# Two decoder layers on one core: experts' pair in another order, eleven weight places in both layers, layer 1's scaled memory kept in HBM

## What was changed

Place 4 has its second tile in layer 0 as well, so that eleven places can be filled ahead in either layer. To free that tile, layer 1's scaled memory is made once, early in layer 0, stored in HBM, and read back into `ring` behind the last down weights of layer 0. The transfers of places 3 and 5 are cut into two halves with a semaphore of their own for the second. Within a pair, the larger expert's further block runs ahead of the smaller blocks in the second half of gate and up; its transposes go to another bank; its down product runs ahead of the smaller blocks'; and the next pair's first gather is cut in pieces between them. ScalarE and VectorE follow that order.

```diff
+        mem_later = [nc.dram_tensor(f"mem_gained_{l}", (P, 2048), F32, kind="Internal").ap() for l in range(1, DEPTH)]
+
...
         def odd_slot(s):
 
+            if s == 4:
+                return streams[:, :, :].rearrange("p s c -> p (s c)")
             return dense[:, s, :] if s < 3 else spare[:, :] if s == 3 else eslot(s)
 
-        def odd_apart(l, s):
-            return s < 4 or l == DEPTH - 1 and s == 4
+        def odd_apart(s):
+            return s < 5
 
 
...
                 def load_of(e, s, odd=False):
-                    dst, src = expert_dmas(l, e, s, odd_of(l) if odd else eslot)
-                    sp.dma_start(dst, src).then_inc(odd_loaded[s] if odd and odd_apart(l, s) else eloaded[s], 16)
+                    dst, src = expert_dmas(l, e, s, odd_slot if odd else eslot)
+                    loaded = odd_loaded[s] if odd and odd_apart(s) else eloaded[s]
+                    if s in (3, 5):
+                        late = late_down_of[l] if s == 5 else late_rows_of[l][int(odd)]
+                        sp.dma_start(dst[:, 0:2048], src[:, 0:2048]).then_inc(loaded, 16)
+                        sp.dma_start(dst[:, 2048:4096], src[:, 2048:4096]).then_inc(late, 16)
+                    else:
+                        sp.dma_start(dst, src).then_inc(loaded, 16)
 
...
                 for u in range(3, 9):
                     load_unit(u)
+                    if l == 0 and u == 3:
+                        for d, place in enumerate(mem_later):
+                            sp.wait_ge(ev("mem_later_gained"), d + 1)
+                            alone(sp)
+                            sp.dma_start(place, spare[:, 2048 * d:2048 * (d + 1)]).then_inc(s_mem_kept, 16)
+                if l == 0:
+                    sp.wait_ge(s_mem_kept, 16 * (DEPTH - 1))
+                    alone(sp)
...
                 load_of(2, 2, True)
-                ahead = int(odd_apart(l, 4))
-                if ahead:
-                    sp.wait_ge(ev("memG_ring"), l)
-                    bank_full(sp, l, "rt")
-                    alone(sp)
-                    load_of(2, 4, True)
+                bank_full(sp, l, "rt")
+                alone(sp)
+                load_of(2, 4, True)
...
                 def large_other_rows(t, odd, it):
 
-                    sp.wait_ge(efilled[3], it)
+                    sp.wait_ge(efilled[2], it)
                     alone(sp)
                     load_expert((t + 1) % PAIRS, 2, not odd)
 
 
                 def large_down(t, odd, it):
 
-                    sp.wait_ge(efilled[5], it * 2 - 1)
+                    sp.wait_ge(efilled[4], it * 2 - 1)
                     alone(sp)
-                    load_expert((t + ahead) % PAIRS, 4, odd != (ahead == 1))
+                    load_expert((t + 1) % PAIRS, 4, not odd)
 
                 def down(t, odd, it):
                     sp.wait_ge(efilled[4], it * 2 - 1)
                     alone(sp)
                     load_expert(t % PAIRS, 5, odd)
-                    if not ahead:
-                        large_down(t, odd, it)
 
                 def turn(t, odd, it, lead):
...
-                    if ahead:
-                        large_down(t, odd, it)
+                    large_down(t, odd, it)
 
...
                 down(PAIRS - 1, True, it)
-
-                sp.wait_ge(efilled[3], it + 1)
+                if l + 1 < DEPTH:
+                    sp.dma_start(memG_b, mem_later[l]).then_inc(s_mem_back, 16)
+
+                sp.wait_ge(efilled[2], it + 1)
                 alone(sp)
 
-            sp.wait_ge(ev("memG_ring"), DEPTH - 1)
...
-                    pe.wait_ge(ev("memG"), l)
+                    pe.wait_ge(s_mem_back, l * 16)
                 if l == 0:
                     turn("x", "mix", 0)
                     turn("x", "mix", 1)
                     pe.wait_ge(mem_gained, 4)
                 unit_loaded(pe, l, 0)
-                two_T("memk", unit_view(0, 8, 256), 0, xnT if l else memG_ring)
+                two_T("memk", unit_view(0, 8, 256), 0, memG_ring)
...
-                def gather(n, b):
-
-                    if b == 0:
+                def gather(n, b, d0=0, d1=4):
+
+                    if b == 0 and d0 == 0:
                         pe.wait_ge(onehot_ready, n + 1)
-                    pe.wait_ge(edrained[b], n + 1)
-                    for d in range(4 * b, 4 * b + 4):
+                    if d0 == 0:
+                        pe.wait_ge(edrained[b], n + 1)
+                    for d in range(4 * b + d0, 4 * b + d1):
...
-                    for b in range(2):
-                        pe.wait_ge(edrained[2 + b], it * 2 + 1)
-                    for half in range(2):
-                        pe.wait_ge(edrained[half], t + 2)
-                        for e in range(2):
-                            expert_loaded(pe, l, t, odd, half * 2 + e)
-                        for k in range(4 * half, 4 * half + 4):
+                    def shared(half, k0, k1):
+                        for k in range(4 * half + k0, 4 * half + k1):
                             for n in range(2):
                                 for e in range(2):
                                     at = (2 * n + e) * SLOTS
                                     w = slot_of(half * 2 + e)[:, (k % 4) * 1024 + n * 512:(k % 4) * 1024 + (n + 1) * 512]
                                     ins = mm(banks[2][at:at + SLOTS, 0:512], xg[:, k, e * SLOTS:(e + 1) * SLOTS], w,
                                              k == 0, k == 7)
-                        ins.then_inc(small_read if half == 0 else efilled[2], 1)
-                        if half == 0:
-                            gather(t, 1)
+                        return ins
+
+                    def larger_further(half):
                         for k in range(4 * half, 4 * half + 4):
                             for q in range(4):
                                 w = slot_of(half * 2)[:, (k % 4) * 1024 + q * 256:(k % 4) * 1024 + (q + 1) * 256]
                                 ins = mm(banks[3][q * SLOTS:(q + 1) * SLOTS, 0:256], xg[:, k, 2 * SLOTS:3 * SLOTS], w,
                                          k == 0, k == 7)
-                        ins.then_inc(half_read if half == 0 else efilled[3], 1)
-                    gather(t + 1, 0)
+                        return ins
+
+                    for b in range(2):
+                        pe.wait_ge(edrained[2 + b], it * 2 + 1)
+                    pe.wait_ge(edrained[0], t + 2)
+                    for e in range(2):
+                        expert_loaded(pe, l, t, odd, e)
+                    shared(0, 0, 4).then_inc(small_read, 1)
+                    gather(t, 1)
+                    larger_further(0).then_inc(half_read, 1)
+
+                    pe.wait_ge(edrained[1], t + 2)
+                    expert_loaded(pe, l, t, odd, 2)
+                    larger_further(1).then_inc(efilled[3], 1)
+                    expert_loaded(pe, l, t, odd, 3)
+                    shared(1, 0, 2)
+                    pe.wait_ge(late_rows_of[l][int(odd)], t * 8 + (8 if odd else 16))
+                    shared(1, 2, 4).then_inc(efilled[2], 1)
+
+                    gather(t + 1, 0, 0, 1)
+                    pe.wait_ge(edrained[3], it * 2 + 3)
+                    pe.wait_ge(edrained[7], it * 2 + 1)
+                    alone(pe)
+                    for c in range(4, 6):
+                        pe.transpose(banks[7][:, c * HD:(c + 1) * HD], hid[UP, c * P:(c + 1) * P], ident[UP, UP])
+                    gather(t + 1, 0, 1, 2)
 
                     pe.wait_ge(pg_ready, it + 1)
-                    pe.wait_ge(edrained[7], it * 2 + 1)
                     alone(pe)
...
                     for k in range(4):
-                        pe.transpose(banks[6][:, k * HD:(k + 1) * HD], hid[UP, k * P:(k + 1) * P], ident[UP, UP])
-                    pe.wait_ge(edrained[3], it * 2 + 3)
-                    alone(pe)
-                    for c in range(4, 6):
-                        ins = pe.transpose(banks[6][:, c * HD:(c + 1) * HD], hid[UP, c * P:(c + 1) * P], ident[UP, UP])
+                        ins = pe.transpose(banks[6][:, k * HD:(k + 1) * HD], hid[UP, k * P:(k + 1) * P], ident[UP, UP])
                     ins.then_inc(efilled[6], 1)
 
-                    pe.wait_ge(edrained[6], it * 2 + 2)
+                    pe.wait_ge(edrained[7], it * 2 + 2)
                     for b in (4, 5):
                         pe.wait_ge(edrained[b], it * 3 + 1)
-                    for e in range(2):
-                        expert_loaded(pe, l, t, odd, 4 + e)
+                    expert_loaded(pe, l, t, odd, 4)
                     for k in range(4):
+                        c = 256 + k % 2 * HD + k // 2 * SLOTS
+                        for q in range(4):
+                            w = slot_of(4)[:, k * 1024 + q * 256:k * 1024 + (q + 1) * 256]
+                            ins = mm(banks[5][q * SLOTS:(q + 1) * SLOTS, 0:256], ht_b[:, c:c + SLOTS], w,
+                                     k == 0, k == 3)
```

(62 more changed lines are left out.)

## The program it belongs to

```python
h = x                                     # (256, 1024); DEPTH = 2 layers
for l in range(DEPTH):
    h = h + token_mixing(rmsnorm(h, norm_mix[l])) @ w_out[l]
    h = h + cross_attention(rmsnorm(h, norm_cross[l]), rmsnorm(mem, norm_mem[l]), wq, wkv, wo)
    h = h + hier_moe(rmsnorm(h, norm_ffn[l]), ...)
return rmsnorm(h, norm_final)

def cross_attention(xn, mem_n, wq, wkv, wo):   # k and v come from the 256 memory tokens
    q = xn @ wq;  k, v = split(mem_n @ wkv);  return softmax(q k^T / 8) v @ wo

def hier_moe(xf, ...):                    # best of 4 groups, then the best 2 of its 8 experts
    gu = ragged_dot(xs, w_gu, sizes)      # 32 experts, each 1024 x 1024 (gate and up)
    g_, u_ = split(gu, 2)
    ys = ragged_dot(silu(g_) * u_, w_dn, sizes)   # each 512 x 1024 (down)
    return scatter_add(ys * gate)
```

## Where the time went without the edit

| | |
|---|---|
| median of 3 runs | 1341.75 us (1341.58 to 1344.03) |
| profiled execution: its own time / span | 1342.83 us / 1340.8 us |
| PE busy / PE weight loads busy | 1216.0 us (91%) / 715.5 us (53%) |
| DVE / ACT / POOL busy | 478.9 / 246.0 / 77.5 us |
| read from HBM / written | 453.53 MB / 1.05 MB, 339 GB/s over the span |
| mean granted TensorE clock | 0.973 of full speed |
| chain that ended last | PE 70%, DMA 22%, DVE 4% |

### Its profile

The page is one execution under the profiler, slowest core; times in us unless marked ns, Lnnn a source line. Parts: engine busy times, 40 slices in busy tenths (PEclk is TensorE's granted clock), DMA queues, the critical chain, the costliest instruction groups (busy, mean ns, idle before and its releaser), DMA issues.

```text
span 1340.8 us, 26036 instructions
## 1 busy us (share of the span) xinstructions
PE 1216.0 (91%) x10680; PEld 715.5 (53%) x10680; DVE 478.9 (36%) x1098; ACT 246.0 (18%) x568; POOL 77.5 (6%) x104
## 2 busy tenths in 40 slices
PE   7999997998998989989899999989999899898995
PEld 6878665444444434434478885654444344343443
DVE  4266436322322223222252763352322232222323
ACT  3013223111111111111120222221111111111111
POOL 0121300100000000000030221000000000000000
PEclk9999998999999989989999999989999999899999
DMA  9251393999999999999943315959999999999993
GB/s 367 100 221 64 133 420 138 392 427 428 429 430 428 426 429 429 429 428 427 415 156 148 134 64 220 407 192 429 427 427 428 429 429 428 427 429 429 428 428 162
DMA packets 33268, 455.28 MB, mean 340 GB/s; under 512 B 3776, under 2 KB 4160, under 8 KB 5312
## 3 DMA queue, kind: packets, MB, share of 16 engines
q1 hardware_dynamic: 33216, 454.59, 81.1%
HBM read 453.53 MB, written 1.05 MB: 339 GB/s over the span
## 4 chain that ended last, share of the span: by engine, by line
PE 70%; DMA 22%; DVE 4%; issue 2%; ACT 1%; SPq 1%; DVEq 0%; ACTq 0%
PE bank L529 67%; DMA share<-in_w_dn 22%; DVE rest L1909 1%; PE bank L759 1%; ACT rest L1310 1%; PE bank L588 1%; PE bank L1066 1%; DMA share<-in_mem 1%; SPq L401 0%; PE bank L1058 0%; ACT streams L1222 0%; DVE h L1527 0%; PE bank L537 0%; DVE share L1601 0%; PE bank L1070 0%
## 5 line engine op out<-in xcount | busy, mean ns | idle before, releaser
L529 PE MATMUL bank<-share,rest 128*32 128x512 f32 (+1 forms) x1920 | 233.3, 546 | 38.2 <-DMA share<-in_w_dn 26.0
L529 PE MATMUL bank<-dense,rest 128*32 128x256 f32 (+2 forms) x1824 | 186.8, 474 | 2.6 <-DMA spare<-in_w_gu 1.6
L529 PE MATMUL bank<-ring,rest 128*32 128x256 f32 (+1 forms) x1792 | 174.9, 480 | 1.8 <-DVE rest L1856 1.8
L529 PE MATMUL bank<-streams,dense 128*128 128x256 f32 (+2 forms) x992 | 167.1, 342 | 1.8 <-ACT streams L1153 1.8
L529 PEld LDWEIGHTS bank<-streams,dense 128*128 128x128 f32 (+1 forms) x992 | 144.9, 178 | 19.4 <-issue 3.5
L529 PE MATMUL bank<-rest 96*128 96x512 f32 (+1 forms) x288 | 122.0, 579 | 34.3 <-DVE rest L1909 34.3
L529 PEld LDWEIGHTS bank<-rest,xhat 128*128 128x128 f32 x1056 | 126.1, 196 | 42.9 <-issue 42.9
L529 PEld LDWEIGHTS bank<-share,rest 128*32 128x32 f32 x1920 | 77.5, 115 | 119.7 <-issue 80.3
L529 PE MATMUL bank<-rest,xhat 128*128 128x96 f32 x1056 | 137.0, 284 | 2.7 <-DVE rest L1814 2.7
L529 PEld LDWEIGHTS bank<-dense,rest 128*32 128x32 f32 (+1 forms) x1824 | 68.8, 111 | 108.5 <-issue 87.0
L529 PEld LDWEIGHTS bank<-ring,rest 128*32 128x32 f32 x1792 | 63.2, 111 | 103.1 <-issue 82.3
(11 more groups left out here) (246 smaller groups left out, 1027.4 us busy)
## 6 DMA issues: line engine op xcount, KB each, us to landing
share<-in_w_dn SPq DMA_DIRECT2D x56, 2048.0 KB, 19.0
ring<-in_w_gu SPq DMA_DIRECT2D x48, 2048.0 KB, 22.0
dense<-in_w_gu SPq DMA_DIRECT2D x48, 2048.0 KB, 23.1
dense<-in_w_units SPq DMA_DIRECT2D x18, 2048.0 KB, 9.5
spare<-in_w_gu SPq DMA_DIRECT2D x16, 2048.0 KB, 27.3
share<-in_w_gu SPq DMA_DIRECT2D x16, 2048.0 KB, 24.1
streams<-in_w_dn SPq DMA_DIRECT2D x8, 2048.0 KB, 31.7
dense<-in_w_units SPq DMA_DIRECT2D x4, 1024.0 KB, 6.0
```

The source lines that it names most:

```text
L529: return pe.matmul(out_ap, lhsT=lhsT, rhs=rhs, start=start, stop=stop, skip_group_check=True)
```

## A guess before measuring

Transfer queues were taken to pace both expert stages, each ending with its last transfer plus the work behind it. Gains of 4.9 (place) and 7.4 us (both tails) sum to 12.3: 1341.75 becomes 1329.5 us, range 1323 to 1336.

## On the chip

Change in run time: -0.42%.

| | before | after |
|---|---|---|
| median, us | 1341.75 (11 runs, 1336.07 to 1344.03) | 1337.13 (11 runs, 1333.63 to 1340.01) |
| ratio to before | | 0.9958, 95% interval 0.9947 to 0.9970 |
| profiled execution, own time / span, us | 1342.83 / 1340.8 | 1334.9 / 1333.0 |
| mean granted clock | 0.973 | 0.972 |

The account below looks back on a forecast made before the run.

Parts of the forecast that it names:

- The eleventh place in layer 0: Before layer 0's experts: one more weight place loaded while the queues stand idle, 4.9 us off the saturated stretch.
- The memory's way through HBM: Layer 1's scaled memory, 1 MB written and 1 MB read back where the queues have room: cost 0.
- The order of the last pair: Each layer's tail: larger expert's product before the last weights, 1.9 us less; copy behind falls from 0.86 to about 0.7.
- Half of the smaller's product done when the last 1 MB lands: Each layer's tail: half the smaller blocks' down product runs before the last weights arrive, 1.7 us less behind the transfer.
- The price of shorter rows: Both expert stages: 64 of 192 transfers halved; if 5% slower, stages 16 us longer, kernel 1345 us; chance of slower 0.04.

## Looking back

### Why the prediction was right in its direction and wrong in its size

The change gained 5.6 us (ratio 0.9958) and not 12.3, because the halved transfers (those of the smaller expert's second gate and up rows and of its down weights, cut in two by columns) slow the weight stream that both expert stages hang on, and give almost nothing back at the end. With the transfers whole and all else as changed the kernel took 1330.8 us, 10.6 less than before (ratio 0.9921): the halves alone cost 5.0 us of what the rest had gained.

- **The eleventh place in layer 0: forecast 4.9 us, right.** The queues stood idle ahead of layer 0's experts (0.26 busy from 220 to 230 us), and one more 2.1 MB place was to fit in. With the place and the stored memory alone the kernel took 1337.2 us, 5.2 less (ratio 0.9961, 1.6 us to either side), and the queues were 0.83 busy there. The memory's way through HBM was forecast at 0; it was not tried by itself, and nothing of it shows beside the place.
- **The order of the last pair: forecast about 4 us for both layers (the larger expert's product of 1.9 us in each, and a shorter copy), right in its mechanism.** With whole transfers the time from the wait for the last down weights to the last addition of the layer fell from 10.84 us in the kernel before to 8.89 in layer 1. The kernel with the new order and whole transfers was 5.4 us faster than the one with the place alone (0.9921 against 0.9961); the intervals of both are 1.7 us to either side, so the 1.4 us over the forecast are not settled.
- **Half of the smaller's product done when the last 1 MB lands: forecast 1.7 us a layer; this step failed.** It assumed that the last down transfer would still set the end. In the changed kernel it did not: leaving that transfer out in both layers left the ratio at 0.9954. With whole transfers TensorE waits, in layer 1's last pair but one, 0.61 us for the smaller expert's second gate and up rows and 1.61 us for the down weights, and then 1.63 us for the last pair's first rows, 3.85 us in all; with halves the three are nothing, 0.55 and 3.33 us, 3.88 in all. So the halves did not take waiting away there, they moved it to the next pair's first rows. Behind the longer wait the granted clock fell to 0.62 for 4 us, and the first product took 5.34 us for 3.64 (6.52 in layer 0, behind 3.33 us too). That made TensorE late for the last half: it landed at 1315.0 us and was first used at 1315.24, and in layer 0 it landed at 657.5 and was first used at 658.99. From its first rows to its last addition the last pair took 27.55 us in layer 1, against 28.45 with whole transfers (1288.93 to 1317.38 us), and 28.73 us in layer 0, against 28.52 (637.86 to 666.59, and 636.62 to 665.14). The halves gave 0.9 us in layer 1 and took 0.2 in layer 0: 0.7 in all, where 3.4 had been forecast.
- **The price of shorter rows: named as the way to the other side and counted as 0 in the sum; that was the larger miss.** The forecast said that 5% on 314 us of halved transfers would be 16 us. It was real, though smaller: the rate of the whole stream fell from 428.3 to 426.1 GB/s, 2.2 us a stage and 4.4 us in all. For the halved places alone, which are a third of the bytes, this works out to 421.7 GB/s, since 3/426.08 = 2/428.3 + 1/421.7 (426.08 is the mean of both stages, before rounding): 1.5% slower, some 9.5 ns for each row that was cut in two. The forecast of 12.3 us, less 2.7 for the halves' missing gain and less these 4.4, is 5.2 us, against 5.6 measured. It is the row and not the transfer: one transfer with rows of 8,128 bytes ran at 424.9 GB/s and 0.9961, and as many further transfers of 64 bytes behind whole rows left it at 428.2 and 0.9918.

The Trainium skill, in "DMA: Bandwidth & Descriptors", section "Specifications", puts line rate at transfers of 512 B and more, and in "Why small descriptors are slow (HBM only)" tells of a fixed cost for each packet. The traces here agree with a fixed cost in that shorter rows are slower, still by 1.5% at 8 KB against 16 KB; on line rate from 512 B the measurement decides, and over a stage of some 417 us of full queues the change lost 2.2 us by it.

What stays open: 4.4 us of slower stream less 0.7 us from the halves make 3.7 us, while the ratios of the two kernels differ by 5.0 us, give or take 2.3, so the two agree within the noise. The profiles say where it lies. From the first refill to the last addition the two expert stages took 433.84 and 431.92 us in the changed kernel and 430.67 and 430.97 with whole transfers, 4.1 us more together. The part between the stages took 224.3 us against 221.3, but 224.6 with whole transfers and the further 64-byte ones, so that this difference is not put down to the halves; these are one profile of each kernel. The pair of kernels that differ in the rows' length and not in early halves (short rows in one transfer 0.9961, whole rows with a further tiny transfer 0.9918) gives 5.8 us, give or take 3, where the rates account for some 4.3. The lower clock was not isolated. In the profile of the kernel with the further 64-byte transfers it fell as well (to a mean of 0.70 from 1293 to 1297 us; 2.32 us of waiting at the last pair's first rows, 4.94 us for the product behind it), and that kernel was as fast as the one with whole transfers alone (0.9918 and 0.9921): from its first rows on its last pair took 28.47 us, as the later waits for the queues were shorter (1.11 us for 1.59 at the down weights, none for 0.60 at the smaller expert's second rows).

### What to carry to other kernels

Where a stage hangs on a full queue, a cut that shortens the rows of its transfers is paid for on the whole stream and gives only once, behind the last one: price both before making it, and cut only the last transfers, or none (cutting only those was not tried). Where the wait of a last step is taken away, ask which wait is next in line, and how fast the engine runs behind it: here it was the one for the last pair's first rows, and the product behind it took up to 2.9 us longer. Memory that can be filled while the queues are idle was worth its bytes at the full rate, within the noise: 2.1 MB gave 5.2 us, where the rate says 4.9.

### What the runs showed of the hardware

- Rows of 8 KB to a partition load 1.5% slower than rows of 16 KB (421.7 against 428.3 GB/s, worked out from the rates of whole stages in which a third of the bytes had short rows). By the same sum rows of 8,128 bytes (424.9 GB/s over whole stages) took 311 ns each, on one of 16 engines, as long as rows of 8,192 bytes.
- Two transfers of 64 partitions in place of one of 128 brought the stream from 428 to 257 GB/s (mean from 300 to 900 us, in an execution of 1903 us, the slowest of seven; the fastest took 1818.6), with the queues still 0.99 busy; if the other two thirds of the bytes kept their rate, these ran at 143 GB/s. The Trainium skill, "SBUF — State Buffer", section "Door 1", says that partitions 0 to 63 reach one of each cluster's two ports, so half of the 16. By that rule alone these places would run at 214 GB/s and the stream at 321 (an estimate from 428.3); the run agrees in direction and lies lower, and why was not tried.
- After TensorE had stood idle for 3.3 us, the granted clock was 0.62 from 1296 to 1300 us at full load, and in the kernel with whole transfers, after 1.6 us of waiting in the same place, it stayed at 1.00. The length of the wait alone does not decide it. In the kernel before, behind a wait of 1.32 us in layer 1's last pair but one, the clock was 0.50 from 1292 to 1294 us and 64 instructions took 7.06 us, while behind the 1.63 us of its last pair the same number took 3.5:

```profile
1291.03 7.06 PE L529 MATMUL bank<-share,rest 128*32 128x512 f32 x64 [1.32 <-DMA share<-in_w_dn]
```

- In the kernel before that slow product cost nothing, as a later wait for the queues took it up. With the eleventh place and the stored memory alone, the product at 1287.19 us took 5.37 us, 1.69 less than this one, and TensorE then waited 2.17 us for the next pair's second rows of the smaller expert, where the kernel before waited 0.47.
